# Value tiles made four at a time with the tokens on the partitions, and last phases rounded in other buffers

## The chip, the cores and the metric

The kernel runs on one core of a Trainium2 chip. The metric is the device time of one execution in microseconds. The kernel before took 2849.5 us (median of three runs, 2842.16 to 2854.03). The profile comes from one further execution that took 2847.17 us; its trace has a span of 2845.4 us.

## The reference

Two layers of a first block and two of a second are applied to 256 tokens of width 2048, all in float32. What matters here is that most of the work is matrix products of 256 tokens with wide weight matrices, and that some columns of their results are attention *values*, which later products need with the tokens on the partitions:

```
x_in = x * (1 + scale) + shift                       # modulation: s_lat @ w_mod[layer] + b_mod
p = h @ w_in;  q, k, v = parts of p                  # first block, layer 1: grouped attention
y = (attend(q, k, v) * silu(p_gate)) @ w_out;  x = post_norm(x, gate * y)
...
for l in range(2):                                   # second block
    h = rms_norm(x) * (1 + scale) + shift
    gq, gk, gv, glr, gz, dq, dk, dv, da, db, dz, aq, ak, av, az = split(h @ w_in[l])
    o_gla  = gated linear attention(gq, gk, gv, glr) ;  * silu(gz)
    o_gdn  = gated delta rule(conv(dq, dk, dv), da, db) ;  * silu(dz)
    o_diff = differential attention(rope(aq), rope(ak), av) ;  * silu(az)
    x = x + gate * (concat(o_gla, o_gdn, o_diff) @ w_out[l])
```

The values are `v` of the grouped attention (512 columns, of the tokens and of the context), `gv` (512 columns) and `av` (1024 columns) of each layer of the second block. The second block also needs the cosine and sine of positions times frequencies.

## The kernel before

**Tiles.** All large products are cut into 346 tiles in one order: phases `ac_in`, `ax_in` (49 tiles each), `ac_out`, `ax_out` (16), `cc_in` (8), `cx_in` (40), `c_out` (16), `s_in2` (60), `s_out2` (16), `s_in3` (60), `s_out3` (16). A tile is 128 columns of a weight matrix against all 2048 rows (16 steps k of 128). Its weights are the stationary operand and 256 tokens move, so its result has the features on the partitions and 256 tokens in half a PSUM bank; tiles alternate between banks G0 and G1 (`Tile.bank`). To keep float32 accuracy every operand is split into an upper part rounded to fp32r and the rest, and three products are summed, 48 matmuls in a tile (line 2393, `part_of_tile`, in two halves of 24).

**Who makes a tile.** SyncE loads 1 MB of raw weights into one of four slots once the tile four places before is done (`load`, line 735). ScalarE rounds them (`upper`, line 866), VectorE subtracts to make the lower part (`lower`, line 1465), TensorE multiplies, and ScalarE (`result`, line 879) or VectorE reads the bank and so frees it. Inputs of a phase are rounded by ScalarE in four quarters (`round_part`, line 871) and lowered by VectorE (`low_part`, line 1454); the first tile of a phase waits quarter by quarter.

**Order.** Each engine has its own loop over the tiles j of a phase. The small work of the mixers (norms, attention, scans) is written as generators that yield slot numbers; slot 2j lies after the first half of tile j on TensorE, slot 2j+1 after the second, and the other engines run the same slots before and after their weight work for tile j+2. The slots of the second block stand in `SLOT`: the rotations are at 87 to 94, the differential attention from 96, its output norm at 107 to 109. Right behind the last rotation, still in slot 94, TensorE waits for the last `rope` of VectorE (line 2168).

**Values.** A value tile comes out with the features on the partitions. ScalarE copies it to SBUF (`vtmp1` or `gt`), TensorE transposes it in two 128x128 pieces in the middle of the next tile (line 2363, `after_first_half`), into the other half of the same bank, and ScalarE copies the result to V1, GV or AV (`values`, line 886). The transposes wait for the first copy, and the next tile in that bank waits for the second (`v_out`).

**Last phases.** `s_in2` and `s_in3` read their rounded input from HR256 and its rest from SLOR; `s_out2` and `s_out3` read HR256 and MR256. As HR256 is read until the last tile of `s_in`, the four quarters for `s_out` are rounded after tile 59 is done.

**GpSimd.** From early on GpSimd multiplies and adds up the modulation weights, in groups of eight units for a pair of 256-column blocks (lines 825 to 833); TensorE turns each finished block into columns in the middle of a fixed tile (line 2356, `MOD_COLS_AT`), and waits there if the group is not finished. Its units are loaded by SyncE in order with the tiles' weights. **Angles**: VectorE makes the rotation angles in one go in `c_out`, j = 5, 13 instructions of 128x256 each waiting for the last; ScalarE takes the sines at j = 7.

## Time and profile before

| | |
|---|---|
| Time of three runs | 2842.16 to 2854.03 us, median 2849.5 |
| Profiled execution, its span | 2847.17 us, 2845.4 us |
| TensorE busy | 2700.5 us (95%) |
| VectorE busy | 1663.4 us (58%) |
| GpSimd busy | 1644.8 us (58%) |
| ScalarE busy | 1208.8 us (42%) |
| Mean granted clock of TensorE | 0.972 of full speed |
| Chain that ended last | TensorE 77%, VectorE 8%, DMA 6%, GpSimd 5% |

Matmuls overlap in the pipe, so a busy TensorE is not one at its peak; what a tile costs is read from the distance of the starts of its matmuls. The shares are averages over stages with different limits, so each stage that the change touches is read by itself.

### The profile page before, as it was taken

What the parts mean: (1) busy time and instruction counts of PE and PEld (TensorE: products, weight loads), DVE (VectorE), ACT (ScalarE), POOL (GpSimd) and SP (SyncE); (2) the same over time, 40 slices, a digit from 0 to 9 for tenths busy, and PEclk for the clock granted to TensorE, in tenths of its full rate; (3) what the DMA queues carried; (4) which work ended last, traced back from release to release, by engine and by line L of the source; (5) the groups of instructions that cost most, each with busy time, mean ns of one, the idle gap of its engine ahead of it and who ended that gap; (6) DMA issues with size and microseconds to landing.
All of it is one profiled execution on the core that took longest, in us unless ns stands there. A gap on an engine that the chain in (4) does not pass through costs nothing.

```text
span 2845.4 us, 50999 instructions
## 1 busy us (share of the span) xinstructions
PE 2700.5 (95%) x22151; PEld 2497.1 (88%) x22151; DVE 1663.4 (58%) x1905; ACT 1208.8 (42%) x1438; POOL 1644.8 (58%) x875
## 2 busy tenths in 40 slices
PE   5799999999999999999999969999999899999999
PEld 2489988888888999989989959999899899998899
DVE  2343444554454657686676655764775557646763
ACT  1243433333433334344576345633453446334442
POOL 0057777997777799988555703064668430546510
PEclk9699999999999999999999979999999999999999
DMA  9998998998887997776555836755667666555665
GB/s 338 288 316 262 269 265 253 277 292 252 237 239 233 281 264 225 222 209 199 156 149 165 229 97 167 186 149 155 184 166 218 177 167 174 157 153 164 168 171 153
DMA packets 891422, 599.19 MB, mean 211 GB/s; under 512 B 22070, under 2 KB 830400, under 8 KB 890688
## 3 DMA queue, kind: packets, MB, share of 16 engines
q1 hardware_dynamic: 887376, 582.83, 72.3%
q10 hardware_dynamic: 3824, 13.11, 1.2%
q8 instruction: 175, 2.87, 0.4%
q14 instruction: 47, 0.39, 0.0%
HBM read 589.46 MB, written 6.29 MB: 209 GB/s over the span
## 4 chain that ended last, share of the span: by engine, by line
PE 77%; DVE 8%; DMA 6%; POOL 5%; ACT 2%; SPq 1%; issue 1%; DVEq 0%; POOLq 0%; ACTq 0%
PE G L2393 57%; DMA ring<-in_w_mod_dram 3%; POOL ring L825 3%; PE A L2332 2%; DMA const<-in_w_mod_dram 2%; DVE ring_r L1465 2%; POOL mod_rows L833 1%; PE A L2453 1%; PE A L2459 1%; PE A L2456 1%; PE G L2475 1%; POOL ring L832 1%; PE A L2638 1%; PE A L2494 1%; DMA ring<-in_w_ada_dram 1%
## 5 line engine op out<-in xcount | busy, mean ns | idle before, releaser
L2393 PE MATMUL G<-H_r,ring_r 128*128 128x256 f32 x10032 | 1695.4, 286 | 37.0 <-DVE S_r L1454 18.7
L825 POOL TENSOR_SCALAR ring<-ring,act_in 128x512 f32<-128x512 f32 x448 | 947.2, 2125 | 1047.5 <-DMA ring<-in_w_ada_dram 820.9
L2393 PEld LDWEIGHTS G<-H_r,ring_r 128*128 128x128 f32 x10032 | 1469.2, 191 | 69.5 <-issue 50.2
L1465 DVE TENSOR_TENSOR ring_r<-ring,ring_r 128x2048 fp32r<-128x2048 f32 x346 | 839.3, 2427 | 278.4 <-ACT ring_r L866 277.4
L866 ACT ACTIVATE ring_r<-ring 128x2048 fp32r<-128x2048 f32 x346 | 661.7, 1912 | 328.3 <-DMA ring<-in_a_w_out_dram 88.3
L2393 PE MATMUL G<-M_r,ring_r 128*128 128x256 f32 x4528 | 787.7, 283 | 0.0
L2393 PEld LDWEIGHTS G<-M_r,ring_r 128*128 128x128 f32 x4528 | 643.7, 189 | 9.2 <-issue 8.6
L2393 PE MATMUL G<-S_r,ring_r 128*128 128x256 f32 x1920 | 546.3, 285 | 0.0
L2393 PEld LDWEIGHTS G<-S_r,ring_r 128*128 128x128 f32 x1920 | 369.1, 192 | 3.4 <-issue 3.3
L833 POOL TENSOR_TENSOR mod_rows<-mod_rows,ring 128x512 f32<-128x512 f32 x196 | 331.8, 1693 | 15.4
L832 POOL TENSOR_TENSOR ring<-ring 128x512 f32<-128x512 f32 x196 | 320.1, 1633 | 16.3
L879 ACT ACTIVATE S<-G 128x256 f32<-128x256 f32 (+1 forms) x138 | 52.9, 383 | 283.7 <-PE G L2393 283.4
L1508 DVE TENSOR_REDUCE small<-G 128x2 f32<-128x256 f32 x46 | 19.5, 424 | 137.3 <-PE G L2356 137.3
L2332 PE MATMUL A<-const,act_in 128*32 128x256 f32 x768 | 70.6, 393 | 13.4 <-DMA const<-in_w_mod_dram 12.0
L1684 DVE SCALAR_TENSOR_TENSOR X<-G,mod,X 128x256 f32<-128x256 f32 x80 | 38.5, 482 | 72.9 <-PE G L2393 72.5
L879 ACT ACTIVATE M<-G 128x256 f32<-128x256 f32 x72 | 27.6, 384 | 121.9 <-PE G L2393 121.9
L2302 PE MATMUL G<-ring,act_in 128*32 128x256 f32 x512 | 48.1, 541 | 21.9 <-DMA ring<-in_w_mod_dram 21.9
L879 ACT ACT_TABLE_LOAD x43 | 55.2, 1283 | 21.4 <-PE G L2393 20.8
L1584 DVE TENSOR_REDUCE small<-G 128x1 f32<-128x256 f32 (+1 forms) x32 | 17.7, 555 | 64.5 <-PE G L2479 64.5
L2302 PEld LDWEIGHTS G<-ring,act_in 128*32 128x32 f32 x512 | 19.9, 147 | 40.3 <-DMA ring<-in_w_mod_dram 22.8
L1117 ACT ACTIVATE E<-G,small 128x512 f32<-128x512 f32 x32 | 24.9, 779 | 70.6 <-DVE small L1788 70.5
L962 ACT ACTIVATE X<-A 128x256 f32<-128x256 f32 (+1 forms) x32 | 15.8, 493 | 81.0 <-PE A L2487 81.0
(440 smaller groups left out, 2547.2 us busy)
## 6 DMA issues: line engine op xcount, KB each, us to landing
ring<-in_w_in_dram SPq DMA_DIRECT2D x120, 1024.0 KB, 5.7
ring<-in_a_w_in_dram SPq DMA_DIRECT2D x98, 1024.0 KB, 6.9
ring<-in_w_ada_dram SPq DMA_DIRECT2D x192, 512.0 KB, 6.6
const<-in_w_mod_dram SPq DMA_DIRECT2D x192, 256.0 KB, 5.4
ring<-in_c_w_in_dram SPq DMA_DIRECT2D x48, 1024.0 KB, 5.9
ring<-in_w_mod_dram SPq DMA_DIRECT2D x16, 2048.0 KB, 18.3
ring<-in_a_w_out_dram SPq DMA_DIRECT2D x32, 1024.0 KB, 6.5
ring<-in_w_out_dram SPq DMA_DIRECT2D x32, 1024.0 KB, 5.9
```

What stands on the lines that cost most here:

```text
L825: g.mark(pool.tensor_scalar(w[:, i, :], w[:, i, :], act_in[:, k, c:c + 1], None, ALU.mult))
L832: g(pool.tensor_tensor(w[:, 0, :], w[:, 0, :], w[:, 1, :], ALU.add))
L833: ins = pool.tensor_tensor(total, total, w[:, 0, :], ALU.add)
L866: act.activation(w_up(tl), w_raw(tl), ACT.Copy).then_inc(w_hi, 1)
L879: act.activation(dst, G[tl.bank][0:rows, 0:SEQ], func).then_inc(bank_free[tl.bank], 1)
L1465: v.tensor_tensor(w_low(tl), w_raw(tl), w_up(tl).bitcast(F32), ALU.subtract).then_inc(w_lo, 1)
L1684: v.scalar_tensor_tensor(out=x[:, j, :], in0=G[tl.bank][:, 0:SEQ], scalar=mod[:, gate:gate + 1], in1=x[:, j, :], op0=ALU.mult, op1=ALU.add ...
L2302: ins = pe.matmul(G[2 * (b % 2)][o:o + 32, 0:BW], act_all[:, 3 * k:3 * k + 32], wide(b % 4)[:, k, :], start=(k < 4), stop=(k >= KT - 4))
L2332: ins = pe.matmul(A[3][o:o + 32, 0:BW], act_all[:, 3 * k:3 * k + 32], gemv_unit(m)[:, i, :], start=(k < 4), stop=(k >= KT - 4), skip_group ...
L2393: ins = pe.matmul(G[tl.bank][:, 0:SEQ], w, x, start=(k == 0 and n_ == 0), stop=(k == KT - 1 and n_ == 2))
L2453: ins = pe.matmul(A[0][:, SEQ:2 * SEQ], wq[:, k, 0:P], QL[:, k, :], start=(k == 0), stop=(k == RT - 1))
L2456: pe.matmul(A[1][:, 0:SEQ], wkv[:, k, 0:P], KVL[:, k, :], start=(k == 0), stop=(k == RT - 1))
```

## The change

1. **Values in fours.** `VALUE_TILES` and `VALUE_NO` give way to `VALUE_QUADS` (eight groups of four neighbouring tiles: `cc_in` 4, `cx_in` 4, and 4, 44 and 48 of `s_in2` and of `s_in3`). Each of the four loads brings a quarter of k (four steps) for all 512 columns, the same 1 MB, with rows of 2 KB instead of 512 B. The tokens are now the stationary operand (128 at a time) and 512 weight columns move: 12 matmuls of 128x512 in each half of a tile, 96 in a group where there were 192 of 128x256. The first half of each tile sums tokens 0 to 127 into one whole bank, the second half tokens 128 to 255 into the other. ScalarE copies each bank to V1, GV or AV in two pieces of 256 columns. The first copies of a value tile, the transposes and the waits on `v_turned` and `v_out` are gone.
2. **Slots.** The differential attention begins at slot 97 in place of 96, its output norm at 108 to 110.
3. **Last phases.** `s_out2` and `s_out3` read their rounded input from HR2. Quarters 0 and 1 are rounded and lowered in tile 58, quarter 2 in tile 59, quarter 3 after it; the last gating is cut into pieces of two tiles.
4. **Angles.** They are cut into six pieces over j = 5 to 10 of `c_out`, the sines move from j = 7 to 13.
5. **Modulation columns.** The rule that places them in tiles now passes over value tiles and the tile ahead of one. Both rules give the same 56 places.

```diff
-VALUE_TILES = {"cc_in": range(4, 8), "cx_in": range(4, 8), "s_in2": [4, 5, 6, 7] + list(range(44, 52)),
-               "s_in3": [4, 5, 6, 7] + list(range(44, 52))}
-VALUE_NO = {}
-for _name, _js in VALUE_TILES.items():
-    for _j in _js:
-        VALUE_NO[FIRST[_name][0] + _j] = len(VALUE_NO)
+VALUE_QUADS = [("cc_in", 4), ("cx_in", 4), ("s_in2", 4), ("s_in2", 44), ("s_in2", 48), ("s_in3", 4), ("s_in3", 44), ("s_in3", 48)]
+VALUE_PART = {FIRST[_name][0] + _j + _i: (_n, _i) for _n, (_name, _j) in enumerate(VALUE_QUADS) for _i in range(4)}
...
-    while _q in MOD_COLS_AT or _q in VALUE_NO or _q + 1 in GEMV_COLS_AT:
+    while _q in MOD_COLS_AT or _q in VALUE_PART or _q + 1 in VALUE_PART or _q + 1 in GEMV_COLS_AT:
...
-        "gdn_obc": 81, "diff_sq": 80, "diff_qs": 83, "diff_bc": 85, "rot": 87, "attn": 96, "diff_o": 107, "diff_obc": 109}
+        "gdn_obc": 81, "diff_sq": 80, "diff_qs": 83, "diff_bc": 85, "rot": 87, "attn": 97, "diff_o": 108, "diff_obc": 110}
...
+        def values_wide(w):
+            return w.rearrange("p k c -> p (k c)").rearrange("p (k c) -> p k c", c=4 * P)
...
-                sp.dma_start(w_raw(tl), wv[:, :, col:col + P]).then_inc(w_full[tl.slot], 16)
+                if tl.q in VALUE_PART:
+                    i = VALUE_PART[tl.q][1]
+                    sp.dma_start(values_wide(w_raw(tl)), wv[:, 4 * i:4 * i + 4, col - i * P:col + (4 - i) * P])\
+                        .then_inc(w_full[tl.slot], 16)
+                else:
+                    sp.dma_start(w_raw(tl), wv[:, :, col:col + P]).then_inc(w_full[tl.slot], 16)
...
-            def values(q, dst):
-
-                if q in VALUE_NO:
-                    no = VALUE_NO[q]
-                    act.wait_ge(v_turned, no + 1)
-                    act.activation(dst, G[q % 2][:, SEQ:2 * SEQ].rearrange("p (t d) -> p t d", t=2), ACT.Copy)\
-                       .then_inc(v_out, 1)
+            def values(q, t, dst):
+
+                n, i = VALUE_PART[q]
+                bank = (q - i + t) % 2
+                if t == 0:
+                    act.wait_ge(v_sum, n + 1)
+                else:
+                    act.wait_ge(tile_done, Tile(q).done)
+                for half in range(2):
+                    c0 = 2 * P * half
+                    act.activation(dst[:, t, c0:c0 + 2 * P], G[bank][:, c0:c0 + 2 * P], ACT.Copy).then_inc(bank_free[bank], 1)
...
-                if j == 7:
+                if j == 13:
...
+                def values_s(j, t):
+                    if j == 47:
+                        after_p("y5_1", l)
+                    values(FIRST[ph][0] + j, t, GV if j == 7 else AV[:, :, (j - 47) * P:(j - 43) * P])
...
+                def round_out(i):
+                    round_part(X_STEPS[f"s_out{l}"] + i, quarter(HR2, i), quarter(XH, i))
...
-                    values_s(j - 1)
+                    if j in (7, 47, 51):
+                        values_s(j, 0)
...
+                    if j == 58:
+                        after_p("diff_obc", l)
+                        round_out(0)
+                        round_out(1)
+                    elif j == 59:
+                        round_out(2)
                 chain.upto(1000)
-                for i in range(4):
-                    if i == 0:
-                        act.wait_ge(tile_done, tile_of(ph, 59).done)
-                    round_part(X_STEPS[f"s_out{l}"] + i, quarter(HR256, i), quarter(XH, i))
-                    if i == 0:
-                        read_s(59)
+                read_s(59)
+                round_out(3)
...
+                yield 5
...
+                for i, part in enumerate(TWO_PI):
                     V(v.scalar_tensor_tensor(out=ang, in0=turns, scalar=-part, in1=ang, op0=ALU.mult, op1=ALU.add))
+                    if i == 1:
+                        yield 8
                 V(v.tensor_scalar(sind, ang, PI_IN, -PI_IN, ALU.min, ALU.max))
...
-                if j == 5:
-                    angles()
+                turning.upto(j)
...
-                def attention_out(i):
-
-                    ins = v.tensor_tensor(XH[:, 8 + 4 * i:12 + 4 * i, :], XH[:, 8 + 4 * i:12 + 4 * i, :],
-                                          df["o"][:, 4 * i:4 * i + 4, :], ALU.mult)
-                    if i == 0:
+                def attention_out(a, b):
+
+                    results_read(v, ph, 50 + b, 51 + b)
+                    ins = v.tensor_tensor(XH[:, 8 + a:8 + b, :], XH[:, 8 + a:8 + b, :], df["o"][:, a:b, :], ALU.mult)
+                    if b < 8:
                         V(ins)
                     else:
                         step(VS, ins, "diff_m", l)
                         V.settle()
-                    v.sem_inc(x_full, 1)
+                    if b % 4 == 0:
+                        v.sem_inc(x_full, 1)
+
+                def low_out(i):
+                    low_part(X_STEPS[f"s_out{l}"] + i, quarter(MR256, i), quarter(XH, i), quarter(HR2, i))
...
+                        attention_out(0, 4)
+                    elif j == 58:
+                        low_out(0)
+                        low_out(1)
+                    elif j == 59:
+                        attention_out(4, 6)
+                        low_out(2)
+                attention_out(6, 8)
+                low_out(3)
...
-                if q - 1 in VALUE_NO:
-                    tl = Tile(q - 1)
-                    pe.wait_ge(bank_free[tl.bank], tl.uses + 1)
-                    src = value_source(q - 1)
-                    for t in range(2):
-                        ins = pe.transpose(G[tl.bank][:, SEQ + t * P:SEQ + (t + 1) * P], src[:, t * P:(t + 1) * P], ident)
...
+            def part_of_values(q, half, hi, lo):
+
+                tl, (n, i) = Tile(q), VALUE_PART[q]
+                t, first = half, Tile(q - i + half)
+                if half == 0:
+                    pe.wait_ge(w_lo, tl.split)
+                if i == 0:
+                    pe.wait_ge(bank_free[first.bank], first.uses)
+                    if half == 0 and q - 2 in MOD_COLS_AT and not own_bank(q - 1):
+                        pe.wait_ge(pool_out, MOD_COLS_AT[q - 2] + 1)
+                for c in range(4):
+                    k = 4 * i + c
+                    wh, wl = values_wide(w_up(tl))[:, c, :], values_wide(w_low(tl))[:, c, :]
+                    xh, xl = hi[:, k, t * P:(t + 1) * P], lo[:, k, t * P:(t + 1) * P]
+                    for n_, (x, w) in enumerate(((xh, wh), (xl, wh), (xh, wl))):
+                        ins = pe.matmul(G[first.bank][:, :], x, w, start=(k == 0 and n_ == 0), stop=(k == KT - 1 and n_ == 2))
+                if half:
+                    ins.then_inc(tile_done, 1)
+                elif i == 3:
+                    ins.then_inc(v_sum, 1)
...
-                        if tt == 0:
-                            pe.wait_ge(v_out, VALUE_NO[FIRST[ph][0] + 45 + 2 * h] + 1)
+                        if u in (0, 4):
+                            results_read(pe, ph, 46 + u, 47 + u)
...
-                product(f"s_out{l}", HR256, MR256, quarters(f"s_out{l}"), Pace(sums_out() if l == 2 else turn_out()))
+                product(f"s_out{l}", HR2, MR256, quarters(f"s_out{l}"), Pace(sums_out() if l == 2 else turn_out()))
```

## Rows read from the trace of the kernel before

**Rows 1.** The page: busy time of TensorE and its weight loads, granted clock in 40 slices.

```profile
PE 2700.5 (95%) x22151; PEld 2497.1 (88%) x22151; DVE 1663.4 (58%) x1905; ACT 1208.8 (42%) x1438; POOL 1644.8 (58%) x875
...
PEclk9699999999999999999999979999999999999999
```

**Rows 2.** Groups by line, TensorE: out<-in, shape, count, busy us, mean ns, idle before.

```profile
L2618 PE MATMUL G<-S,E 128*128 128x512 f32 x64 | 32.7, 593 | 0.7 <-DVE E L1745 0.7
...
L2363 PE MATMUL G<-const,S 128*128 128x128 f32 x64 | 13.0, 286 | 9.5 <-ACT S L879 9.4
```

**Rows 3.** Timeline, TensorE: start, us, then line, shape, count [idle before].

```profile
1204.90 0.28 PE L2393 MATMUL G<-X_r,ring_r 128*128 128x256 f32 x1
...
1212.35 0.28 PE L2393 MATMUL G<-X_r,ring_r 128*128 128x256 f32 x1
...
1338.22 1.02 PE L2618 MATMUL G<-S,E 128*128 128x512 f32 x2
...
1701.80 0.28 PE L2706 MATMUL G<-S_r,E_r 128*24 128x256 f32 x1
...
1702.85 0.28 PE L2706 MATMUL G<-S_r,E_r 128*24 128x256 f32 x1
```

**Rows 4.** Timeline, TensorE, around the transposes in `s_in2` tile 8.

```profile
1748.52 0.28 PE L2393 MATMUL G<-S_r,ring_r 128*128 128x256 f32 x1
...
1749.09 0.28 PE L2393 MATMUL G<-S_r,ring_r 128*128 128x256 f32 x1
```

**Rows 5.** Timeline of `cc_in`: TensorE, VectorE and GpSimd.

```profile
1222.06 0.44 PE L2363 MATMUL G<-const,S 128*128 128x128 f32 x2 [2.88 <-ACT S L879]
...
1227.36 2.29 DVE L1671 TENSOR_SCALAR M<-X,mod 128x256 f32<-128x256 f32 x4
...
1236.34 1.39 DVE L1671 TENSOR_SCALAR M<-X,mod 128x256 f32<-128x256 f32 x4
...
1243.04 4.58 POOL L825 TENSOR_SCALAR ring<-ring,act_in 128x512 f32<-128x512 f32 x2 [7.82 <-DMA ring<-in_w_ada_dram]
```

**Rows 6.** Windows: stretch, its us, busy us (count) per engine, clock, DMA share, GB/s.

```profile
1213.77:1241.06 27.29, 20.83 (x160) 20.02 (x158) 27.18 (x24) 11.42 (x14) 20.86 (x10) 0.94 0.59 172
```

**Rows 7.** Timeline of the rotations, `s_in2` and `s_in3`: TensorE and VectorE.

```profile
2055.87 0.69 DVE L2166 TENSOR_TENSOR E<-A,const 128x512 f32<-128x512 f32 x1 [1.47 <-PE A L2907]
...
2065.56 0.38 PE L2393 MATMUL G<-H_r,ring_r 128*128 128x256 f32 x1 [2.11 <-DVE M L2168]
...
2632.46 0.69 DVE L2166 TENSOR_TENSOR E<-A,const 128x512 f32<-128x512 f32 x1 [1.47 <-PE A L2907]
...
2650.70 0.58 PE L2393 MATMUL G<-H_r,ring_r 128*128 128x256 f32 x1 [3.05 <-DVE M L2168]
```

**Rows 8.** Window of `s_in2` tiles 48 to 51, columns as in rows 6.

```profile
2069.78:2104.51 34.73, 33.94 (x271) 32.65 (x270) 26.95 (x50) 20.84 (x48) 21.38 (x13) 0.99 0.57 153
```

**Rows 9.** Timeline, TensorE, `s_in3` tile 50, before its transposes.

```profile
2675.51 0.44 PE L2363 MATMUL G<-const,S 128*128 128x128 f32 x2 [1.46 <-ACT S L879]
```

**Rows 10.** Windows from `s_in2` and `s_in3`, last matmul, to `s_out` tile 1.

```profile
2156.64:2170.50 13.86, 10.05 (x51) 9.59 (x50) 12.25 (x7) 6.08 (x6) 13.52 (x6) 0.63 0.49 144
2742.42:2752.84 10.42, 7.63 (x51) 7.16 (x50) 8.36 (x7) 6.08 (x6) 0.00 (x0) 0.84 0.38 101
```

**Rows 11.** Timeline at these two transitions: ScalarE, TensorE, VectorE.

```profile
2156.95 1.06 ACT L871 ACTIVATE H_r<-X 128x1024 fp32r<-128x1024 f32 x1 [1.77 <-PE G L2393]
...
2159.86 0.55 PE L2393 MATMUL G<-H_r,ring_r 128*128 128x256 f32 x1 [2.95 <-DVE M_r L1454]
...
2743.83 1.23 DVE L1454 TENSOR_TENSOR M_r<-X,H_r 128x1024 fp32r<-128x1024 f32 x1 [1.10 <-ACT H_r L871]
```

**Rows 12.** Window from GpSimd's second unit of a group to its last.

```profile
2141.89:2206.41 64.52, 60.71 (x482) 59.70 (x481) 39.18 (x25) 24.97 (x24) 60.05 (x28) 0.92 0.79 221
```

**Rows 13.** Timeline, TensorE, `s_out2` tile 7: the columns of that group.

```profile
2208.18 0.38 PE L2356 MATMUL A<-const,mod_rows 128*128 128x128 f32 x2
```

**Rows 14.** Timeline, TensorE, `c_out` tile 7.

```profile
1602.80 0.36 PE L2393 MATMUL G<-H_r,ring_r 128*128 128x256 f32 x1 [0.59 <-DVE X L1684]
```

More of the change, by code:

```diff
@@ L1147, in _ @@
                 chain.upto(2 * j)
-                if j == 0:
-                    values_kv("cc_in", 7)
-                values_kv("cx_in", j - 1)
+                if j == 7:
+                    values_kv("cx_in", 0)
                 if j in (30, 34, 38):
@@ L2403, in product @@
                     for half in range(2):
-                        part_of_tile(q, half, hi, lo, x_no if j == 0 else None)
+                        if q in VALUE_PART:
+                            part_of_values(q, half, hi, lo)
+                        else:
+                            part_of_tile(q, half, hi, lo, x_no if j == 0 else None)
                         if half == 0:
```

64 lines of the change are left out of this document (19 added, 45 removed).

## The prediction

> **What bounds the kernel now.** I read the page first: TensorE is busy 95% of the span, VectorE and GpSimd 58%, ScalarE 42%, and only the second and the 24th slice show a granted clock below 0.9 [rows 1]. So time goes down where TensorE has fewer or denser instructions, or where one of its few waits goes, and nowhere else; but what a tile really costs has to come from distances of starts. The timeline gives them: two starts of one stretch, 1204.90 and 1212.35, are 63 matmuls apart, 118.25 ns each, so a tile of 48 takes 5.68 us [rows 3]. The groups by line then show what the value tiles cost beyond that: 64 transposes, with 9.4 us of waits for ScalarE's copy ahead of them [rows 2]. The timelines and windows of the touched stretches say who sets the pace in each: in `cc_in` VectorE, busy 27.18 of 27.29 us [rows 6]; in tiles 44 to 47 the rotations on VectorE, at whose end TensorE waits 2.11 and 3.05 us [rows 7]; in tiles 48 to 51 TensorE, with VectorE at 26.95 of 34.73 [rows 8]; at the two ends of `s_in` the rounding of the last input [rows 10, 11]; shortly behind the first of them GpSimd [rows 12, 13].
>
> **Streaming of the wide matmuls.** A group of four value tiles now takes 192 x 118.25 = 22.70 us. After the change it takes 96 x p, and no fp32r matmul of 512 columns is in the trace. Bounds: if all cost is per column, p = 2 x 118.25 = 236.5 ns and nothing is gained. The other end is the f32 product of 512 columns: its pair took 1.02 us and one has a mean of 0.593, so one more costs 0.427 us [rows 2, 3]; taken as two passes over its columns, a pass is 214 ns, and 96 x 214 = 20.5 us, a gain of 2.2. Weights of 24 columns instead of 128 leave the pitch at (1702.85 - 1701.80) / 9 = 117 ns [rows 3], so what stands above the pure columns is per instruction, and half the instructions is the right lever. I take 222 ns, between the ends and nearer to the measured pass: 21.3 us, **1.4 us a group** (0 to 2.2).
>
> The Trainium skill ("TensorE: Matmul & The Clock Gate", section "Back-to-back issue gap") puts the distance of two matmuls at the columns over 2.4 GHz plus a couple of nanoseconds. By that rule 256 columns should take 109 ns where the row shows 118.25, and 512 should take 216, a gain of 2.0 us a group; the trace disagrees with it by 9 ns where it can be held against it.
>
> **Transposes.** Around a pair two matmuls three pitches apart start 0.57 us apart: 0.57 - 3 x 0.118 = 0.22 us inserted [rows 4]. Four pairs a group: 0.9 us, all gone. So a group that TensorE bounds gains **2.3 us**. The four loads bring the same bytes in longer rows, the slots are reused in the same order, and SyncE issues as many transfers; I cost that at nothing (the tile's split is ready over a tile ahead; where it isn't, the tile's own wait shows it). The new reads of a bank (two of 256 columns for ScalarE, the first half's sum while the second runs) have half a tile, 2.8 us, before the bank is wanted again; at 42% load [rows 1] I cost them at nothing too, up to 1 us a group in the attention's slots.
>
> **`cx_in`**: TensorE-bound there: 2.3. **`s_in2`, `s_in3`, tiles 4 to 7**: 2 x 2.3 = 4.6.
>
> **`cc_in`**: TensorE's waits (2.88 us for ScalarE at 1222.06 [rows 5], and another like it) look like a gain, but VectorE is busy for 27.18 of 27.29 us [rows 6]; a faster TensorE only waits for VectorE's lower parts instead. What it sets off is worse: tile slots free sooner, so GpSimd's next unit, for which it waited 7.82 us until 1243.04, lands sooner, beside VectorE's last work; there four shifts take 1.39 us while GpSimd idles and 2.29 while it works [rows 5]. Two or three such stretches cost about 2 us, of which I charge 1.0: **-1.0** (-3 to +1.5).
>
> The Trainium skill ("SBUF — State Buffer", section "Who interferes with whom") says that the two share a port pair, which VectorE's faster modes hold exclusively; 2.29 against 1.39 agrees.
>
> **Tiles 44 to 47.** Their end is set by the last `rope`. VectorE gains only what it waits for TensorE: 1.47 us in `s_in2`, and at least 1.47 with more of the kind in `s_in3` [rows 7], there up to the 2.3 that TensorE can come sooner. **1.5 + 2.3 = 3.8** (0 to 4.6). Beginning the attention one slot later costs nothing behind such a wait.
>
> **Tiles 48 to 51.** TensorE is busy and at clock 0.99 [rows 8], so 2.3 each, plus the waits before the transposes, 1.46 us in `s_in3` tile 50 [rows 9], some of it given back because ScalarE's and VectorE's turn around the softmax has its own length: 2.4 in `s_in2`, 3.2 in `s_in3`, **5.6** (2 to 7).
>
> **Angles.** The wait of 0.59 us in `c_out` tile 7 is VectorE's, late by the angles in one go [rows 14]; in pieces of two or three it fits beside each tile. **+0.6** (-0.5 to +1). The sines come at j = 13, with ScalarE lightly loaded.
>
> **Last phases.** From tile 59 to tile 1 of `s_out` a tile and half a pair take 5.80; the windows are 13.86 and 10.42 us at clocks of 0.63 and 0.84 [rows 10], an excess of 8.06 and 4.62. It is ScalarE's 1.06 a quarter, VectorE's 1.23 a quarter and the wait of 2.95 for the first lower part [rows 11]. After the change only quarter 3 is left behind tile 59: a read of the bank (about 0.4, an estimate from 1.06 for 1024 columns), the last gating (0.69 at that size [rows 7]), 1.06 and 1.23, with hand-overs about 3.8 us; TensorE needs it after 36 matmuls, 4.26 us. I leave 0.6 of residue. `s_out3`, where GpSimd has no work: 4.6 - 0.6 = **4.0** (3.3 to 4.6). The rounding ahead of it lies in tiles 58 and 59, where both engines have slack; without it the old order returns piece by piece.
>
> `s_out2` could give 8.06 - 0.6 = 7.4. But its tile 7 takes the modulation columns at 2208.18, 1.8 us behind GpSimd's last unit [rows 12, 13]. GpSimd was busy 60.05 of the 64.52 us of that group; if it lost all its idle time it would end at 2201.9, more likely 2203.5, and TensorE would stand there at 2200.8. **What is late next is GpSimd**: a new wait of about 2.7 (1.1 to 5.6), and after it a stretch at the lower clock, 0.7 more. **4.0** (1 to 7).
>
> The modulation columns stand in the same 56 places: 0.
>
> **Sum.** 2.3 + 4.6 - 1.0 + 3.8 + 5.6 + 0.6 + 4.0 + 4.0 = 23.9 us. The profiled execution took 2847.2 us (span 2845.4, 1.8 around it): 2823.3. It lies 2.3 below the median 2849.5; carried over to that, 2825.6, so **2825 us**. Its own range is 2818 to 2832.
>
> **Rivals.**
> A, the gains are swallowed where another engine is close: GpSimd holds `s_out2` fully (4.0 gone), VectorE tiles 44 to 47 (3.8), ScalarE's softmax part of tiles 48 to 51 (3). For it: VectorE at 27.18 of 27.29 and GpSimd at 60.05 of 64.52. Against: VectorE had 22% idle in tiles 48 to 51 [rows 8]. Gain 13: 2837.
> B, the cost is per column, p = 236.5: seven groups lose 1.4, 9.8: 2835. For it: nothing between 117 and 118.25 depends on the weights. Against: a pass of the f32 product at 214.
> C, everything goes through: p = 216 (0.6 x 7 = 4 more; this is also what the page's rule gives) and GpSimd keeps up in `s_out2` (3.4 more): 31 us, 2818. For it: GpSimd's units are loaded by the tiles' progress, so it speeds up with TensorE. Against: 118.25 where 256 columns at 2.4 GHz alone would give 107, so 222 needs half of that rest gone already.
> D, the other side: a moving operand of 512 columns takes fp32r down to the two passes of plain f32, 427 ns a matmul [rows 2, 3]. 96 x 0.427 = 41.0 us a group against 22.7, 18.3 x 8 = 146 us more, and the 9.8 not gained: about 2981. It decides from a pitch of 222 + 23.9 / (8 x 96) = 253 ns on, and from 272 ns the kernel is slower by 0.5%. Against it: fp32r at 256 columns runs at near one pass, and nothing in these rows ties the pass count to the width.
>
> **Chances.** Forecast 0.50, A 0.16, B 0.14, C 0.16, D 0.04. A measurement of this kernel can tell about 0.5%, 14.2 us, from no change: faster below 2835.3, slower above 2863.7. About half of A and of B ends above 2835.3, so faster 0.82, same 0.14, slower 0.04. The range 2808 to 2840 takes in C with 10 us to spare, A and B, and leaves out D and the tails.
>
> **What would show it.** Starts of the wide matmuls 222 ns apart (236: B; 216: C; 427: D), no transposes. In `cc_in` VectorE without idle time, GpSimd started sooner, four shifts at over 2 us, TensorE waiting for lower parts, the window of 27.29 no shorter. At the last `rope` TensorE still waits, 3 us or more; VectorE's 1.47 is gone. Windows of tiles 48 to 51 at 32.3 us. No 0.59 in `c_out` tile 7. Windows of 13.86 and 10.42 down to about 6.5, and ahead of the columns in `s_out2` tile 7 a wait of some 3 us for GpSimd, with a lower clock behind it. The prediction would be wrong with a pitch above 236, with ScalarE late with the new bank reads (TensorE idle at the first matmul of the tile behind a group), or with quarter 2 or 3 of the last input landing after its 36 matmuls.

## The result, and the profile after

The changed kernel took 2836.23 us (median of six runs, 2833.73 to 2845.31) where the kernel before took 2847.95 (six runs). The ratio is 0.9961, with a 95% interval of 0.9945 to 0.9978: 11.1 us faster, 6 to 16 by the interval. The forecast was a gain of 23.9 us, to 2825. The time lies in the stated range, but the gain is less than half of what was forecast. Rival B, whose time was 2835, names the right cost of the wide matmul; the rest of the miss has other places.

The page of the changed kernel has 832 TensorE instructions fewer, and TensorE is busy for only 3.5 us less [rows 1]:

```profile
PE 2697.0 (95%) x21319; PEld 2458.9 (87%) x21319; DVE 1648.7 (58%) x1907; ACT 1197.5 (42%) x1406; POOL 1663.2 (59%) x875
```

The two profiled spans differ by 9.8 us, but TensorE reaches `cc_in` 4.9 us later in the changed kernel's profile (1183.29 against 1178.36), in code that the change does not touch. In other runs of these kernels that point lies between 1179.9 and 1185.7. So the sum is made from `cc_in` on, stretch by stretch, each cut at the first matmul of a tile. First the kernel before; the columns are those of [rows 6]: stretch, its us, busy us (count) of TensorE, its weight loads, VectorE, ScalarE and GpSimd, then granted clock, DMA share and GB/s.

```profile
1178.36:1260.12 81.76, 74.93 (x625) 72.42 (x623) 69.84 (x62) 34.73 (x37) 69.57 (x33) 0.98 0.71 206
1260.12:1293.59 33.47, 33.47 (x274) 31.37 (x273) 22.15 (x16) 14.81 (x16) 32.43 (x17) 1.00 0.76 220
1584.02:1651.82 67.80, 66.92 (x564) 64.77 (x563) 39.63 (x39) 22.10 (x14) 39.84 (x21) 1.00 0.79 212
1726.76:1757.72 30.96, 30.96 (x270) 30.71 (x269) 18.06 (x12) 12.97 (x15) 17.03 (x9) 1.00 0.76 204
2021.39:2036.33 14.94, 13.62 (x120) 12.67 (x117) 12.68 (x15) 6.31 (x8) 14.42 (x9) 1.00 0.72 206
2036.33:2069.78 33.45, 31.34 (x214) 27.40 (x213) 30.59 (x31) 9.72 (x11) 23.89 (x11) 0.96 0.62 173
2069.78:2133.58 63.80, 62.05 (x515) 59.47 (x515) 46.92 (x75) 39.16 (x71) 39.15 (x24) 1.00 0.64 174
2151.08:2176.18 25.10, 21.29 (x146) 20.83 (x145) 18.52 (x10) 10.60 (x10) 24.50 (x11) 0.80 0.68 190
2736.64:2758.66 22.02, 19.23 (x150) 18.76 (x149) 13.80 (x12) 10.19 (x9) 0.00 (x0) 0.92 0.53 144
```

In order: `cc_in` to `cx_in` tile 3, in what follows "the first stretch"; `cx_in` 4 to 8; `c_out` 4 to 14; then in `s_in2` tiles 4 to 8, 42 and 43, 44 to 47, 48 to 55; tile 59 to `s_out2` tile 1; last the same turn of layer 3, tile 59 of `s_in3` to `s_out3` tile 1. The changed kernel, the same stretches:

```profile
1183.29:1266.50 83.21, 76.64 (x520) 69.48 (x519) 70.34 (x62) 33.55 (x33) 69.53 (x34) 0.94 0.64 203
1266.50:1298.76 32.26, 32.26 (x170) 25.50 (x169) 22.70 (x16) 13.50 (x12) 30.55 (x15) 1.00 0.76 228
1587.40:1653.90 66.50, 66.50 (x565) 64.70 (x563) 41.69 (x40) 22.11 (x14) 41.32 (x20) 1.00 0.80 215
1728.67:1758.41 29.74, 29.74 (x166) 24.95 (x165) 16.47 (x12) 11.55 (x11) 16.26 (x9) 1.00 0.75 212
2021.90:2039.06 17.16, 15.12 (x120) 14.07 (x117) 14.90 (x16) 6.29 (x8) 16.10 (x10) 0.90 0.49 179
2039.06:2072.36 33.30, 30.56 (x113) 21.87 (x111) 29.08 (x30) 8.41 (x7) 20.74 (x9) 0.95 0.50 174
2072.36:2133.02 60.66, 59.76 (x410) 53.41 (x409) 43.00 (x74) 37.43 (x67) 42.29 (x23) 1.00 0.65 183
2150.50:2175.56 25.06, 20.10 (x147) 19.60 (x145) 18.98 (x11) 11.17 (x11) 24.04 (x11) 0.86 0.76 213
2730.54:2748.89 18.35, 17.67 (x151) 17.47 (x149) 13.87 (x13) 8.30 (x7) 0.00 (x0) 1.00 0.64 173
```

Read the second column against each other. The stretches with a group that TensorE bounds lose 1.21 (33.47 to 32.26) and 1.22 us (30.96 to 29.74), the angles' stretch 1.30, tiles 48 to 55 3.14. The first stretch has grown by 1.45 and tiles 42 and 43, where nothing was changed, by 2.22; tiles 44 to 47 and the first transition stand still; the second transition has lost 3.67. With the `s_in3` stretches of the same kind (4 to 8: 1.23 less; 42 and 43: 1.85 less, 19.05 to 17.20; 44 to 47: 0.39 more; 48 to 55: 2.68 less) the sum is 12.4 us, beside the 11.1 of the timed runs. From `cc_in` to its end the changed trace is 14.7 us shorter; the other 2.3 us lie in none of these stretches. That 12.4 and 11.1 lie so near is partly luck: the kernel with the new angles alone (experiment 5), old code in every other stretch, takes 7.6 us less in the eleven of them that were read than the kernel before did here, 4.1 of it in tiles 42 and 43 of `s_in3` and 2.7 in the first transition.

### The profile page after: what moved, and what is told of

Same layout as the page of the kernel before. It is cut to its first block, busy times and chain, and to the rows that moved or that the text cites. A ratio compares the mean times of both kernels' runs of the same rounds, so it can differ in the third digit from the quotient of the medians.

```text
span 2835.6 us, 49284 instructions
## 1 busy us (share of the span) xinstructions
PE 2697.0 (95%) x21319; PEld 2458.9 (87%) x21319; DVE 1648.7 (58%) x1907; ACT 1197.5 (42%) x1406; POOL 1663.2 (59%) x875
## 4 chain that ended last, share of the span: by engine, by line
PE 77%; DVE 8%; DMA 6%; POOL 5%; ACT 2%; SPq 1%; issue 1%; DVEq 0%; POOLq 0%; ACTq 0%
PE G L2393 53%; PE G L2412 4%; DMA ring<-in_w_mod_dram 3%; POOL ring L828 3%; PE A L2350 2%; DVE ring_r L1470 2%; POOL mod_rows L836 1%; DMA const<-in_w_mod_dram 1%; PE A L2477 1%; PE A L2483 1%; POOL ring L835 1%; PE A L2480 1%; PE A L2661 1%; PE G L2499 1%; PE G L2642 1%
## 5 line engine op out<-in xcount | busy, mean ns | idle before, releaser
L828 POOL TENSOR_SCALAR ring<-ring,act_in 128x512 f32<-128x512 f32 x448 | 961.7, 2158 | 1024.7 <-DMA ring<-in_w_ada_dram 798.3
L2393 PE MATMUL G<-H_r,ring_r 128*128 128x256 f32 x9008 | 1496.5, 286 | 35.0 <-DVE S_r L1459 19.2
L2393 PEld LDWEIGHTS G<-H_r,ring_r 128*128 128x128 f32 x9008 | 1307.8, 191 | 60.6 <-issue 42.0
L1470 DVE TENSOR_TENSOR ring_r<-ring,ring_r 128x2048 fp32r<-128x2048 f32 x346 | 825.3, 2387 | 280.3 <-ACT ring_r L869 279.2
L2393 PE MATMUL G<-M_r,ring_r 128*128 128x256 f32 x4464 | 773.0, 284 | 0.0
L2393 PE MATMUL G<-S_r,ring_r 128*128 128x256 f32 x1536 | 437.5, 285 | 0.0
L2393 PEld LDWEIGHTS G<-S_r,ring_r 128*128 128x128 f32 x1536 | 296.1, 193 | 0.1
L2412 PE MATMUL G<-ring_r,H_r 128*128 128x512 f32 x512 | 178.5, 419 | 8.2 <-DVE M L2180 6.3
L2412 PEld LDWEIGHTS G<-ring_r,H_r 128*128 128x128 f32 x512 | 98.9, 193 | 37.9 <-DVE M L2180 8.0
L2412 PE MATMUL G<-ring_r,S_r 128*128 128x512 f32 x192 | 77.6, 404 | 0.0
```

The costliest lines, as they stand in the source:

```text
L828: g.mark(pool.tensor_scalar(w[:, i, :], w[:, i, :], act_in[:, k, c:c + 1], None, ALU.mult))
L1470: v.tensor_tensor(w_low(tl), w_raw(tl), w_up(tl).bitcast(F32), ALU.subtract).then_inc(w_lo, 1)
L2393: ins = pe.matmul(G[tl.bank][:, 0:SEQ], w, x, start=(k == 0 and n_ == 0), stop=(k == KT - 1 and n_ == 2))
L2412: ins = pe.matmul(G[first.bank][:, :], x, w, start=(k == 0 and n_ == 0), stop=(k == KT - 1 and n_ == 2))
```

## The experiments

The stretches of these windows are the measure in what follows. Those that TensorE bounds repeat within 0.03 us from trace to trace; those in which VectorE and GpSimd take part do not, and of them only differences that several traces show count. "The transition" is the stretch from tile 59 of `s_in` to tile 1 of `s_out`, both included.

**1. Wide matmuls halved.**

```diff
-ins = pe.matmul(G[first.bank][:, :], x, w, start=..., stop=...)
+for c0 in (0, SEQ):
+    ins = pe.matmul(G[first.bank][:, c0:c0 + SEQ], x, w[:, c0:c0 + SEQ], start=..., stop=..., skip_group_check=True)
```

The sums of the value tiles come out wrong in this form, and why was not followed. It streams the same columns over the same stationary operands, so it serves as a measure of time alone.

> The changed kernel, each wide matmul of 512 columns cut into two of 256 with the same stationary operand, no transposes as before. Theory 1 (streaming costs by the column, almost nothing by the instruction; the changed kernel's trace has the wide matmuls 234 ns apart, against 2 x 118.25): pitch 118 ns, every value tile 0.08 us longer, 32 of them 2.6 us at most in all, no other wait moved; the time is that of the changed kernel plus 1 to 3 us, about 2838. Theory 2 (a matmul has a fixed cost that the wide form saves, my forecast's 222 ns a pair short of it): 14 ns a pair or more come back, 768 x 14 = 10.8 us, about 2847.

Measured: 2835.42 us, ratio 0.9963 (0.9949 to 0.9977), that is no slower than the changed kernel. The timeline of the changed kernel's first group (TensorE; start, us, then line, shape, count) shows the wide ones, 14 matmuls between these two starts, (1212.27 - 1209.01) / 14 = 0.233 us:

```profile
1209.01 0.39 PE L2412 MATMUL G<-ring_r,H_r 128*128 128x512 f32 x1
...
1212.27 0.40 PE L2412 MATMUL G<-ring_r,H_r 128*128 128x512 f32 x1
```

and that of the halved ones 30 matmuls between these, (1265.61 - 1262.11) / 30 = 0.1167 us:

```profile
1262.11 0.63 PE L2413 MATMUL G<-ring_r,H_r 128*128 128x256 f32 x4
...
1265.61 0.63 PE L2413 MATMUL G<-ring_r,H_r 128*128 128x256 f32 x4
```

Two of 256 columns take as long as one of 512, and `cx_in` tiles 4 to 8 take 32.27 us against 32.26:

```profile
1261.64:1293.91 32.27, 32.27 (x266) 30.20 (x265) 23.03 (x16) 13.50 (x12) 31.33 (x15) 1.00 0.76 228
```

So theory 1 holds, and more sharply than it was put: cutting cost not 0.08 us a tile but nothing. Of the 1.21 us that a group gains, four pairs of transposes are 0.9. The other 0.3 is 118.25 ns a matmul [rows 3] become 116.7; it does not come from the width. What else is new in these matmuls is the exchange of operands (tokens stationary, weights moving); whether that is the cause was not tried, so the cause of the 0.3 stays open.

**2. GpSimd's arithmetic cut to 8 of 512 columns**, in the kernel before and in the changed one. The other modulation columns are left out (the first unit of each group is still added up whole); loads and semaphores stay.

```diff
-pool.tensor_scalar(w[:, i, :], w[:, i, :], ...)
+pool.tensor_scalar(w[:, i, 0:8], w[:, i, 0:8], ...)
```

> The kernel before, with GpSimd computing 8 of the 512 columns of each unit (the other modulation columns are left out; its loads and semaphores stay). It is the base for the next run. Expected: VectorE's operations at their short times everywhere, 128x256 shifts 1.39 instead of 2.29 us for four, and every place where TensorE waits for VectorE beside GpSimd shorter; 15 to 60 us below the kernel before.

> The changed kernel with the same cut of GpSimd's work. Theory 1 (besides the streaming term, the missing part of the gain was lost to GpSimd beside VectorE): the difference between this run and the one before it is larger than 11.7 us, near 18: the first transition gives about 4 as the second does, cc_in costs nothing, tiles 44 to 47 give 0.5 to 1.5 each. Theory 2 (GpSimd has no part in it): the difference stays at 10 to 13 us.

Measured: 2801.86 us (ratio 0.9847, 0.9823 to 0.9872) and 2787.47 (0.9791, 0.9768 to 0.9813). GpSimd's work, which looks free at 58%, costs 41 us in the kernel before and 49 in the changed one, by the medians (the 49 across two series of runs). Without it the same change is worth 14.4 us by the medians of four runs each, between the two theories. The thirteen stretches of these two traces (`s_in3` 4 to 8 is not among them, `s_out2` 2 to 15 is) differ by 12.2 us; with GpSimd's full work they differ by 11.2. So GpSimd took little of the change's worth in all; what it did is to move it about. Windows of `cc_in` to `cx_in` tile 3, tiles 42 and 43, 44 to 47, and the first transition, first the kernel before with the cut:

```profile
1166.67:1239.19 72.52, 72.52 (x625) 71.00 (x623) 55.65 (x62) 35.34 (x37) 21.88 (x35) 1.00 0.81 233
1994.55:2008.58 14.03, 13.63 (x120) 12.66 (x117) 11.77 (x16) 6.31 (x8) 1.95 (x7) 1.00 0.76 218
2008.58:2040.75 32.17, 30.07 (x214) 26.13 (x213) 27.46 (x30) 9.72 (x11) 13.45 (x13) 1.00 0.65 180
2119.99:2141.67 21.68, 18.97 (x146) 18.57 (x145) 15.37 (x10) 10.61 (x11) 8.92 (x11) 0.92 0.81 228
```

then the changed one with it:

```profile
1170.61:1241.89 71.28, 71.28 (x520) 65.36 (x519) 54.96 (x62) 33.70 (x33) 20.32 (x35) 1.00 0.75 236
1991.27:2005.30 14.03, 13.63 (x120) 12.67 (x117) 11.84 (x13) 6.31 (x8) 2.49 (x7) 1.00 0.62 220
2005.30:2037.96 32.66, 30.56 (x112) 21.90 (x111) 27.69 (x33) 8.40 (x7) 10.30 (x13) 0.95 0.53 177
2115.12:2135.00 19.88, 17.57 (x146) 17.16 (x145) 15.51 (x11) 10.75 (x11) 6.15 (x12) 1.00 0.93 254
```

The first stretch now gains 1.24 where it lost 1.45, and tiles 42 and 43 are the same to the hundredth at 14.03. The first transition gains 1.80, less than half of the 4 of theory 1. Against that theory, too, tiles 44 to 47 lose 0.49. Here are the windows of their last half tile, behind TensorE's wait for the last `rope`, which is 2.10 us in both kernels; first the kernel before, then the changed one:

```profile
2037.81:2040.75 2.94, 2.94 (x24) 2.94 (x25) 2.15 (x1) 0.00 (x0) 2.55 (x3) 1.00 0.00 0
2033.51:2037.96 4.45, 4.45 (x12) 3.53 (x13) 2.15 (x1) 0.00 (x0) 3.00 (x4) 0.62 0.00 0
```

So the last `rope` does come 1.02 us sooner, 28.21 us from the start of the stretch in place of 29.23, and the half tile behind it takes 1.51 longer, at a granted clock of 0.62 in place of 1.00. That is a mean of the levels of 1.2 and 2.4 GHz. The waits are equally long, so why the clock falls behind one of them and not behind the other is not shown.

**3. The last input's work pulled forward.** The trace of the changed kernel at the first transition: TensorE (idle before a matmul in brackets, with what ended it), VectorE, ScalarE.

```profile
2163.12 0.38 PE L2393 MATMUL G<-H_r,ring_r 128*128 128x256 f32 x1 [3.94 <-DVE M_r L1459]
...
2166.13 0.58 PE L2393 MATMUL G<-H_r,ring_r 128*128 128x256 f32 x1 [1.02 <-DVE M_r L1459]
```

```profile
2156.36 3.41 DVE L1470 TENSOR_TENSOR ring_r<-ring,ring_r 128x2048 fp32r<-128x2048 f32 x1
2159.69 1.74 DVE L2245 TENSOR_TENSOR X<-X,M 128x512 f32<-128x512 f32 x1
2161.47 1.60 DVE L1459 TENSOR_TENSOR M_r<-X,H_r 128x1024 fp32r<-128x1024 f32 x1
2162.99 0.68 DVE L2245 TENSOR_TENSOR X<-X,M 128x512 f32<-128x512 f32 x1
2164.85 1.23 DVE L1459 TENSOR_TENSOR M_r<-X,H_r 128x1024 fp32r<-128x1024 f32 x1 [1.18 <-ACT H_r L874]
```

```profile
2149.38 1.92 ACT L869 ACTIVATE ring_r<-ring 128x2048 fp32r<-128x2048 f32 x1 [3.97 <-DMA ring<-in_w_out_dram]
...
2156.17 1.04 ACT L874 ACTIVATE H_r<-X 128x1024 fp32r<-128x1024 f32 x1
```

TensorE stands 3.94 us before quarter 2 and 1.02 before quarter 3. Quarter 2 was rounded by 2157.2, but VectorE has the weights of the next tile (3.41 us in place of 2.29, beside GpSimd) and a gating (1.74 in place of 0.68) ahead of its lower part, which itself takes 1.60. Quarter 3's gating and lower part, behind it, take 0.68 and 1.23. And all of that starts late, as ScalarE waits 3.97 us for the weights' DMA ahead of 2149.38, with the rounding of quarters that are ready queued behind it. In the experiment both engines do the quarters first:

```diff
 # ScalarE, j == 58, ahead of upper(...)
+for i in range(3): round_out(i)
 # VectorE, ahead of lower(...)
+if j == 58: attention_out(4, 6); low_out(0); low_out(1); low_out(2)
+elif j == 59: attention_out(6, 8); low_out(3)
```

> The changed kernel with the work for the last input pulled forward: ScalarE rounds quarters 0, 1 and 2 at the start of tile 58, ahead of the rounding of the weights for which it waits 3.97 us of DMA there; VectorE gates tiles 56 and 57 and lowers quarters 0 to 2 ahead of that tile's weights, and takes the last gating and quarter 3 ahead of the weights of the tile after. Theory 1 (at the first transition VectorE's queue is what is late: weights' lower part of 3.41 us, gating 1.74 and lower parts of 1.6 while GpSimd works beside it, all behind weights that land late): TensorE's waits of 3.94 and 1.02 us in tile 0 and 1 of s_out2 shrink to at most 1.5 together, the granted clock there stays near 1, 3 to 5 us gained at the first transition and 0 to 1 at the second: about 2832. Theory 2 (what is late there is the data or GpSimd's group of modulation columns): the wait only moves, to the weights of tile 1 or to the columns in tile 7, and the time stays at 2836.

Measured: 2836.47 us, ratio 0.9979 (0.9963 to 0.9995), no gain in the time. The windows (transition; then to `s_out2` tile 15) and the row of TensorE at tile 7:

```profile
2148.57:2167.64 19.07, 17.46 (x147) 17.16 (x145) 15.06 (x9) 8.31 (x8) 18.71 (x7) 1.00 0.95 257
2167.64:2252.56 84.92, 80.24 (x660) 78.27 (x659) 38.66 (x32) 29.13 (x27) 54.54 (x30) 0.96 0.74 199
```

```profile
2204.48 0.69 PE L2371 MATMUL A<-const,mod_rows 128*128 128x128 f32 x2 [4.68 <-POOL mod_rows L836]
```

The transition fell from 25.06 to 19.07 us, at a clock of 1.00, and the stretch behind it rose from 77.66 to 84.92: TensorE waits 4.68 us for GpSimd's group before the columns and runs on at a lower clock. Theory 1 was right about the cause at the transition and theory 2 about the account. The wait for GpSimd that my forecast put at 2.7 us is real, and it was hidden behind the waits for VectorE.

**4. The columns of `s_out2` two tiles later, alone and with the third; the changed kernel again; the change without its last phases.**

```diff
-MOD_COLS_AT[_q] = _p
+MOD_COLS_AT[_q + _p - 44 if _p in (46, 47) else _q] = _p
-if l == 2 and j == 11:
+if l == 2 and j == 13:
     gains(3)
```

> The changed kernel with the modulation columns of s_out2 taken two tiles later (tiles 9 and 10 in place of 7 and 8; the norm's gains made at tile 13 in place of 11). Theory 1 (in the changed kernel the transition is held by VectorE's queue and only after it is freed by GpSimd's group): nothing gained, 2836 within 3 us; from s_in2 tile 59 to s_out2 tile 15 the stretch stays at about 98.9 to 102.7. Theory 2 (GpSimd's group alone holds s_out2, as the forecast had it): 3 to 4 us gained.

> Both: the last input's work pulled forward and the columns of s_out2 taken two tiles later. Theory 1: the 5.98 us that the first of the two gained at the transition are kept (19.1 us from s_in2 tile 59 to s_out2 tile 1), and the 7.3 us it gave back in s_out2 tile 7 (wait of 4.68 for GpSimd and the lower clock behind it) are gone: 6 us below the changed kernel, about 2830. Theory 2 (GpSimd's group is later still, or holds tile 9 too): 0 to 3 us gained, a wait for GpSimd at tile 9.

Measured: alone 2836.10 us (ratio 0.9953, 0.9936 to 0.9970), against 2837.69 for the changed kernel in the same series (0.9967, 0.9950 to 0.9985): nothing that can be told, and 25.00 + 77.67 in the two stretches. With the third experiment's edit 2830.85 (0.9939, 0.9917 to 0.9960):

```profile
1185.69:1270.89 85.20, 77.18 (x520) 70.43 (x519) 69.85 (x62) 33.54 (x33) 65.76 (x34) 0.92 0.62 198
2155.95:2175.04 19.09, 17.47 (x147) 17.17 (x146) 15.09 (x9) 8.31 (x8) 18.73 (x7) 1.00 0.90 250
2175.04:2254.27 79.23, 77.85 (x660) 75.91 (x659) 41.16 (x32) 29.27 (x27) 56.48 (x30) 1.00 0.79 213
```

19.09 + 79.23 is 4.4 us less than the changed kernel's 25.06 + 77.66; 1.6 of the 6.0 is still given back at tile 10, where TensorE waits 1.4 us for VectorE's storing of a column. The whole times' intervals overlap, so what is shown of this gain is the windows. Its median is the lowest of the kernels with all the arithmetic, but for that of experiment 6, which can't be told from it. The first line (`cc_in` to `cx_in` tile 3) is the same code as in the changed kernel, and 2 us longer than there.

> The changed kernel itself once more, to see which stretches repeat and which depend on how GpSimd's units happen to fall beside VectorE's work. Theory 1: the stretches without GpSimd or bound by TensorE repeat within 0.1 us (cx_in tiles 4 to 8: 32.26, s_in2 4 to 8: 29.74, s_out3's start: 18.34), the stretch from s_in2 tile 59 to s_out2 tile 1, 25.05 us, lies anywhere from 21 to 25. Theory 2: it repeats as well, and the 21.27 us of the kernel with halved matmuls has another cause.

The changed kernel once more: what TensorE bounds repeats within 0.01 us (32.25, 29.75), and what GpSimd is part of does not, as theory 1 had it.

The transition took 24.04 here, 25.06 in the first profile, 25.00 with later columns and 21.27 with halved matmuls. The code of the transition is the same in all four; the spread of 4 us is probably that of VectorE's instructions beside GpSimd, but no run held GpSimd's timing fixed, so this is not shown.

> The changed kernel with the last phases as before (rounded input in the same buffer, all four quarters after tile 59). Theory 1: the first transition is no worse than with the change, 25.1 us or less from s_in2 tile 59 to s_out2 tile 1; the second one takes 22.0 instead of 18.3. So 3.7 us slower than the changed kernel, about 2840. Theory 2 (the edit is worth what was forecast, 4 + 4): 8 us slower, about 2844.

Measured: 2840.29 us (ratio 0.9967, 0.9954 to 0.9981), 2.6 above the changed kernel of the same series, with intervals that overlap. The second transition:

```profile
2729.73:2753.46 23.73, 20.60 (x150) 20.13 (x149) 13.80 (x12) 10.19 (x9) 0.00 (x0) 0.86 0.49 134
```

The first is 23.49, in the middle of what the edit gives; the second takes 23.73 against 18.35. So theory 1 holds in the main, though the second transition is longer than its 22.0: the edit of the last phases is worth nothing that can be told in `s_out2` and 4 to 5 us in `s_out3`, where GpSimd is idle.

**5. The parts alone.**

```diff
 # values_only: values in fours and later slots; HR256 last phases, angles at j == 5
 # angles_only: the kernel before, angles in six pieces
 # last_only:   the kernel before, last phases from HR2
```

> The values in fours alone (with the later attention slots); last phases and angles as before. Theory 1: cx_in tiles 4 to 8 32.26 us, s_in 4 to 8 29.74 each, tiles 48 to 55 3 us shorter each, cc_in 1.5 to 3.7 longer, and in s_in2 tiles 42 and 43 17.2 in place of 14.9: 5 to 8 us below the kernel before in its trace, counted from cc_in on. Theory 2 (the forecast): 15 us.

> The kernel before with the angles in six pieces alone. Theory 1: c_out tiles 4 to 14 take 66.5 us instead of 67.8, nothing else moves by itself: 1.3 us less, not to be told from no change in the time. Theory 2 (the 1.3 belongs to the values): 67.8 stays.

> The kernel before with the last phases' edit alone. Theory 1: the first transition stays at 23 to 25 us (25.1 before), the second falls from 22.0 to 18.3: about 4 us less in all. Theory 2 (4 + 4 as forecast): the first falls to 21.

Measured: 2837.76 (ratio 0.9974, 0.9961 to 0.9988), 2842.49 (0.9992, 0.9980 to 1.0005) and 2836.95 us (0.9983, 0.9969 to 0.9996). Theory 1 is right for the angles and for the last phases. For the values the ratio says 7.4 us (3 to 11), within the 5 to 8 of theory 1 and not the 15 of theory 2. Their trace from `cc_in` on does not bear that out: it is 13.8 us shorter than that of the kernel before. But that of the angles alone, an edit worth 1.3, is 8.1 shorter, so such a difference of two whole traces decides nothing. The first stretch of the values alone, 81.67 us, is not longer than before, against theory 1. In the traces the angles alone give 66.50 us in their stretch (67.80 before), the last phases alone 23.15 and 18.34 in the two transitions. The kernel with the angles alone, whose transitions are the old code, has 22.37 and 23.74: old and new code cannot be told apart in the first. Tiles 42 and 43 of `s_in2` took 14.94 to 15.19 us in all three kernels with the old value tiles, and 17.11 to 17.29 in all nine with the new ones and GpSimd's full work. The loss there belongs to the values in fours, although it lies 34 tiles behind their group and just ahead of the next. In the kernel before, an instruction of VectorE, TensorE's wait behind it, and the window of the half tile after that:

```profile
2023.43 0.29 DVE L2143 TENSOR_SCALAR S<-S 128x256 f32<-128x256 f32 x1
```

```profile
2028.64 0.44 PE L2899 MATMUL G<-const,S 128*128 128x128 f32 x2 [1.32 <-DVE S L1924]
```

```profile
2030.09:2033.04 2.95, 2.95 (x29) 2.95 (x26) 2.74 (x3) 2.22 (x3) 2.87 (x2) 1.00 1.15 328
```

The same three in the changed kernel:

```profile
2023.93 0.95 DVE L2155 TENSOR_SCALAR S<-S 128x256 f32<-128x256 f32 x1
```

```profile
2029.88 0.44 PE L2921 MATMUL G<-const,S 128*128 128x128 f32 x2 [2.04 <-DVE S L1936]
```

```profile
2031.40:2035.76 4.36, 4.36 (x28) 4.36 (x25) 4.23 (x5) 2.13 (x3) 4.18 (x3) 0.63 0.48 184
```

The same instruction takes 0.95 us in place of 0.29. GpSimd works in both kernels there, but before, this instruction began just ahead of a gap between two of GpSimd's (2023.49 to 2023.57), and now an addition of GpSimd (2023.45 to 2024.74) lies over its start and most of it. Behind it TensorE's wait for VectorE grows from 1.32 to 2.04, and the clock of the next 4.36 us is 0.63 where it was 1.00. That GpSimd is the cause is shown by experiment 2, where both kernels take 14.03; why GpSimd's instructions fall otherwise against VectorE's was not followed.

**6. GpSimd silent in `cc_in`**, on top of the fourth experiment's kernel. As its groups in `cx_in` end later, TensorE takes their columns two to eight tiles later too.

```diff
+    a, b, back = FIRST["cc_in"][0] + 1, FIRST["cc_in"][0] + 10, FIRST["cc_in"][0] + 56
+    if a < q < b:
+        return pool_units_even(a)
+    late = pool_units_even(b) - pool_units_even(a)
+    return pool_units_even(q) - (late * (back - q) // (back - b) if b <= q < back else 0)
```

> The kernel with both earlier corrections (last input's work pulled forward, columns of s_out2 two tiles later), and besides that GpSimd gets no new unit with the loads of cc_in tiles 2 to cx_in tile 1 and catches up over the 46 tiles behind. Theory 1 (in cc_in GpSimd's work beside VectorE's is what holds the chain of norm, lower parts and shifts): the stretch from cc_in tile 0 to cx_in tile 3 falls from 83 to 85 us to between 72 and 76, cx_in grows by 1 to 2 by closer units, in all 7 to 10 us gained on the 2830.9 of the two corrections alone: about 2823. Theory 2 (the wait only moves, since GpSimd's groups in cx_in come later than their columns): waits for GpSimd in cx_in tiles 9 to 37, 0 to 3 us gained.

Measured: 2829.54 us (ratio 0.9946, 0.9929 to 0.9962), the same as without it within what can be told. The windows are `cc_in` to `cx_in` tile 3, `cx_in` 4 to 8, `c_out` 4 to 14; below them who ScalarE waited for in `cx_in` tiles 1 to 14 (waited for, us in total, times, longest):

```profile
1184.17:1255.01 70.84, 70.84 (x516) 64.92 (x515) 53.66 (x57) 32.00 (x32) 15.53 (x8) 1.00 0.59 179
1255.01:1290.89 35.88, 32.59 (x171) 25.44 (x169) 22.66 (x15) 15.28 (x13) 34.76 (x18) 1.00 0.73 219
1587.76:1658.67 70.91, 68.16 (x564) 66.29 (x563) 43.46 (x40) 22.50 (x15) 42.21 (x22) 0.98 0.79 208
```

```profile
ACT ring_r L878 <- DMA ring<-in_c_w_in_dram: 44.1, 10, 8.4
```

The first stretch falls from 85.20 to 70.84 us: TensorE busy in all of it, at full clock, VectorE down from 69.85 to 53.66. Theory 1 is right about `cc_in`, not about the account. And `cx_in` 4 to 8 takes 3.6 us more, tiles 9 to 29 8.5 more and `c_out` 4 to 14 4.4: the units that GpSimd catches up on make weights land late (44.1 us of ScalarE's waits, ten of them), and the chains of `cx_in` behind ScalarE. So the wait moves, as theory 2 had it, but not to GpSimd's columns: in tiles 9 to 29 the trace has no wait of TensorE for GpSimd. What is taken off one stretch comes back in the next three.

## Why the prediction was right or wrong

Three terms of the sum failed: the 4.0 of `s_out2`, the 3.8 of tiles 44 to 47 and the 1.4 a group for streaming; and the loss in tiles 42 and 43 had no term.

**Streaming: wrong in size, and the step is the choice of 222 ns.** The choice leaned on the pass of the plain f32 product, 214 ns, which fp32r does not reach, and on a fixed cost for each instruction, for which the row with 24-column weights was no evidence: it says that the weights' width costs nothing, not that an instruction does. The pitch is 233 ns, which is twice that of 256 columns. The upper bound of the forecast, 236.5, was the right reading. The Trainium skill ("TensorE: Matmul & The Clock Gate", section "Back-to-back issue gap") has a rule for the gap of a single matmul by which it should be near 216, and for a stream of 512 columns with its weight loads it has about 131. Both widths here lie 7 to 8% above the rule, 116.7 and 233 ns, and 233 is far from 131, so the measurement decides; it is no constant per instruction that sets the two widths apart from the rule.

**Transposes: right**, 0.9 a group. The five groups that TensorE bounds were forecast at 2.3 + 4.6 + 5.6 = 12.5 and gave 1.2 + 2.5 + 5.8 = 9.5. The 5.8 is measured over tiles 48 to 55, as the attention begins one slot later and part of its work falls behind tile 51. It lies near the 5.6 of tiles 48 to 51 although streaming gave less, because TensorE's idle time there fell by 2.5 us over the two layers (1.75 and 2.76 us to 0.90 and 1.07), where I had taken 1.0 of waits: two errors that cancel, which is luck. Without GpSimd's arithmetic the same tiles give 2.07 a layer.

**Tiles 44 to 47: wrong, 3.8 forecast, 0.2 lost.** I let VectorE turn all its idle time before [rows 7] into gain, 1.5 and 2.3 us, and put no price on the clock behind the wait. The last `rope` did come sooner, counted from the start of the stretch, but by 0.38 us in `s_in2` and 0.49 in `s_in3`. Part of VectorE's idle time went (in `s_in3` its waits for TensorE were 0.77 and 1.15 us in place of 1.47 and 1.47), but there its instructions beside GpSimd took 1.5 us more (busy 29.63 us in the stretch against 28.15). And the half tile behind the wait took 4.45 and 5.28 us in place of 4.22 and 4.40, at clocks of 0.62 and 0.50 in place of 0.66 and 0.63, behind longer waits (2.74 and 3.58 in place of [rows 7]). Without GpSimd `rope` comes 1.02 sooner and the clock takes more than that. Where VectorE sets the end of a group of tiles, a faster TensorE keeps only part of its lead, and can pay for the wait in clock.

**`cc_in`: right in sign and mechanism, somewhat larger** (-1.0 forecast; -1.45 in the first profile, -1.82 in the second, -3.7 at most and 0 in two, against [rows 5, 6]). GpSimd's next unit starts 59.3 us behind the first matmul of `cc_in` where it started 64.7 behind it, and four shifts that had taken 1.38 us take 2.40 beside it.

**Angles: right**, and larger, 1.3. In the kernel before with GpSimd's arithmetic cut the stretch takes 66.50 us with the angles in one go too: what the pieces save is the time that GpSimd's work adds to them.

**`s_out3`: right**, 3.7 of 4.0.

**`s_out2`: wrong, 4.0 forecast, 0 measured.** The step that failed is "only quarter 3 is left behind tile 59", which I took from [rows 10, 11]. The price of quarter 3 was right: its gating and lower part took 0.68 and 1.23. But quarter 2 was late as well, and TensorE's longer wait, 3.94 us, is for that one. I had said that both engines have slack in tiles 58 and 59, with no word on the weights of the next tile, which are queued between quarter 1 and quarter 2. VectorE took 3.41 for them, then 1.74 and 1.60 for quarter 2, and all of it began late, as ScalarE had waited 3.97 for the weights' DMA. The queue was to be read in full, as [rows 12] shows GpSimd busy all through it. GpSimd is only part of it: without its arithmetic the transition gains 1.80 (experiment 2), and with the quarters first it gains 6.0 beside GpSimd's full work (experiment 3). The wait for GpSimd's columns that I had put behind it stayed hidden; it came out as 4.68 us once the queue was mended.

**Tiles 42 and 43: not in the forecast.** I followed every engine's queue but held GpSimd's units fixed against VectorE's. In the pair of profiles this nearly cancels over the two layers (+2.22 and -1.85); against the other traces of old code (14.93 in `s_in3` too) it is a loss of over 2 us a layer.

The sum of the misses in the pair of profiles is 3.0 (the five groups, streaming less the waits) + 4.0 (44 to 47) + 4.0 (`s_out2`) + 0.8 (`cc_in`, 42 and 43) less 0.4 (angles and the last transition), which is 11.5 before rounding, the distance between 23.9 and 12.4. Of the rivals, B had its mechanism right, A two of its three places (`s_out2` and 44 to 47, though the first not by GpSimd's group), C none, and D's doubling did not happen. That B's time, 2835, lies 1.2 us from the measured one is luck: of the 9.8 us that it takes off for streaming the five groups lost 3.0, and the rest went in places that B left as forecast.

## What to carry to other kernels

A wider matmul saves instructions, not time, where the pitch is already by the column; compare the pitch at two widths before counting on it, and count what else the new form removes. Where two engines slow each other, price each instruction in a queue by the row in which the other engine works, and read the whole queue of the engine that ends the wait, the routine weight work in it too. And when a wait is taken away, look for the next one behind it: here moving either of the two late things alone gave nothing and moving both gave 4 us in the windows.
